# Differential attention units: the scores issued ahead of the weighted values and of both halves of the weights' transposes

### Which function is being tuned?

```python
def block(args):                      # one block of 128 queries
    qi, start = args
    scores = jnp.einsum('bqhcd,bkhcd->bhcqk', qi, kf) * scale      # c: two maps per head
    q_pos = (start + jnp.arange(Q_BLOCK)).astype(jnp.float32)
    dist = jnp.abs(q_pos[:, None] - key_pos[None, :])
    scores = scores - slopes[None, :, None, None, None] * dist
    probs = jax.nn.softmax(scores, axis=-1)
    weights = probs[:, :, 0] - lam * probs[:, :, 1]
    return jnp.einsum('bhqk,bkhd->bqhd', weights, vf)
o = rmsnorm(o, subln_w) * (1.0 - lambda_init)
```

### What does the change do?

On TensorE the scores of every unit are issued first in the step, and the two halves of the transposes follow each other. On ScalarE the exponential of map 1 comes ahead of the outputs and of both copies. On VectorE the pass over map 1 comes ahead of the normalisation of queries and keys, and the pass over map 0 behind the weights.

```diff
                 for u in range(UNITS + 3):
-                    if MERGED <= u < UNITS:
+                    if u < UNITS:
                         scores(u)
                     if u >= 3:
                         weigh_values(u - 3)
                     if 2 <= u < UNITS + 2:
                         transpose_weights(u - 2, 0)
-                    if u < MERGED:
-                        scores(u)
-                    if 2 <= u < UNITS + 2:
                         transpose_weights(u - 2, 1)
                     if u < MERGED:
                         transpose_qk(u + T)
...
                     if u in split_in:
                         split_w(split_in[u])
-                    if 2 <= u < UNITS + 2:
-                        copy_weightsT(u - 2, 0)
+                    if u < UNITS:
+                        exps(u, 1)
                     if u >= 3:
                         outputs(u - 3)
                     if 2 <= u < UNITS + 2:
+                        copy_weightsT(u - 2, 0)
                         copy_weightsT(u - 2, 1)
-                    if u < UNITS:
-                        exps(u, 1)
                     if u < MERGED:
                         high_parts(u + T)
...
                     if u < MERGED:
                         sums(u + T)
+                    if u < UNITS:
+                        neg_scores(u, 1)
                     if u < MERGED:
                         normed(u + T)
                     if u in split_in:
                         split_w(split_in[u])
-                    if u < UNITS:
-                        neg_scores(u, 1)
-                        neg_scores(u, 0)
                     if u >= 1:
                         weights(u - 1)
+                    if u < UNITS:
+                        neg_scores(u, 0)
                     if u < MERGED:
                         low_parts(u + T)
```

### What did one profiled run look like?

One profiled execution on the slowest core, in us unless ns is written; L12 is line 12 of the kernel. 1 busy time (PEld: TensorE's weight loads), 2 busy tenths in 40 slices (PEclk: granted clock), 3 DMA queues, 4 the chain that ended last, 5 costly groups with the idle time before them and its releaser, 6 DMA issues. The chain is left out here.

```text
span 1772.8 us, 21734 instructions
## 1 busy us (share of the span) xinstructions
PE 1509.0 (85%) x7021; PEld 1139.5 (64%) x7021; DVE 1049.6 (59%) x1535; ACT 781.1 (44%) x1343; POOL 362.5 (20%) x415
## 2 busy tenths in 40 slices
PE   5997994899998869876999999957974699999981
PEld 4796654799998758643766766723662566766750
DVE  4551892477776733243677777639345677677654
ACT  4234852355655741123655555512122355555530
POOL 2000001211211000111333443411010233443430
PEclk9998996999999989997999999976997799999995
DMA  5000003101000040266699999938032499999957
GB/s 194 30 21 0 1 1 94 37 1 36 1 1 1 1 190 1 100 278 232 246 364 356 361 356 350 358 136 356 1 121 109 173 357 350 357 367 362 353 210 290
DMA packets 87617, 316.95 MB, mean 179 GB/s; under 512 B 23105, under 2 KB 41195, under 8 KB 60408
## 3 DMA queue, kind: packets, MB, share of 16 engines
q1 hardware_dynamic: 64793, 265.65, 39.6%
q0 software_dynamic: 19296, 33.60, 5.0%
q10 hardware_dynamic: 3456, 16.78, 2.3%
HBM read 298.13 MB, written 54.53 MB: 199 GB/s over the span
## 5 line engine op out<-in xcount | busy, mean ns | idle before, releaser
L88 DVE TENSOR_TENSOR w_lo_e<-w_raw,w_hi_e 128x2048 fp32r<-128x2048 f32 x128 | 292.5, 2293 | 105.5 <-ACT w_hi_e L1690 105.4
L1690 ACT ACTIVATE w_hi_e<-w_raw 128x2048 fp32r<-128x2048 f32 x124 | 237.3, 1921 | 59.2 <-DMA w_raw<-in_expert_w 58.2
L1653 PE MATMUL ps<-w,hiddenT_e 128*128 128x512 f32 x512 | 235.9, 604 | 8.5 <-DVE hiddenT_e L1737 8.5
L1673 PE MATMUL ps<-w_hi_e,xT_hi_e 128*128 128x512 f32 x512 | 206.6, 404 | 0.0
L1673 PE MATMUL ps<-w_hi_e,xT_lo_e 128*128 128x512 f32 x512 | 200.7, 392 | 0.0
L1673 PE MATMUL ps<-w_lo_e,xT_hi_e 128*128 128x512 f32 x512 | 200.3, 391 | 0.0
L1653 PEld LDWEIGHTS ps<-w,hiddenT_e 128*128 128x128 f32 x512 | 98.8, 193 | 109.0 <-issue 104.2
L88 DVE TENSOR_TENSOR xT_lo_e<-ps,xT_hi_e 128x512 fp32r<-128x512 f32 x132 | 85.1, 686 | 87.5 <-ACT xT_hi_e L1696 87.5
L1598 POOL DMA_INDIRECT y_rows<-y_block_e,scatter_rows x64 | 64.9, 1014 | 351.0 <-DVE y_block_e L1742 316.6
L1701 ACT ACTIVATE y_block_e<-ps 128x512 f32<-128x512 f32 x64 | 38.2, 598 | 194.5 <-PE ps L1653 194.5
L888 PE MATMUL ps<-w_qkv_hi,hT_mix_hi 128*128 128x384 f32 x256 | 91.8, 359 | 26.8 <-DVE w_qkv_lo L88 26.8
(11 more groups left out here) (327 smaller groups left out, 2908.2 us busy)
## 6 DMA issues: line engine op xcount, KB each, us to landing
w_raw<-in_expert_w SPq DMA_DIRECT2D x128, 1024.0 KB, 14.0
w<-in_expert_w SPq DMA_DIRECT2D x64, 1024.0 KB, 8.8
h_rows<-h_ffn SPq DMA_DIRECT2D x16, 512.0 KB, 15.1
y_by_token_mix<-y_rows SPq DMA_DIRECT2D x8, 1024.0 KB, 12.4
w_fourier_dft<-fourier_rows SPq DMA_DIRECT2D x4, 2048.0 KB, 25.1
y_by_token<-y_rows ACTq DMA_DIRECT2D x8, 1024.0 KB, 10.1
w_qkv_raw<-in_w_in SPq DMA_DIRECT2D x12, 512.0 KB, 5.4
w_ssd_raw<-in_w_in SPq DMA_DIRECT2D x5, 1024.0 KB, 5.6
```

Of the source, the lines that this page charges most:

```text
L88: return e.tensor_tensor(out=out, in0=a, in1=b, op=op)
L1653: last = nc.tensor.matmul(g.ps[:, 5 + half, :], hT[:, j, :], w2s[:, s, j, half * HALF:(half + 1) * HALF], start=j == 0, stop=j == 1)
L1673: last = nc.tensor.matmul(g.ps[:, s, :], a[:, s, j, :], b[s][:, :, j, :], start=j == 0 and n == 0, stop=j == KT - 1 and n == 2)
L1690: nc.scalar.activation(wh[s][:, n, :, :], raw[:, s, n, :, :], ACT.Copy).then_inc(whr, 1)
```

### How long did it take before?

| what | value |
| --- | --- |
| time, median of 3 | 1773.66 us (1772.59 to 1774.59) |
| the profiled execution: time / span | 1774.64 us / 1772.8 us |
| TensorE matmul busy over the span | 1509.0 us (85%) |
| VectorE / ScalarE busy over the span | 1049.6 us (59%) / 781.1 us (44%) |
| mean granted TensorE clock | 0.925 |
| `neg_scores` pass (L1087), 64 of them | first at 347.6, last at 612.9 us, mean 1.28 us |
| exponential (L971), 64 of them | mean 1.15 us |

### Did it help?

Change in run time: +1.6%.

The changed kernel takes 1802.05 us (median of 4, 1799.75 to 1802.95) against 1773.74 us before: 28.3 us or 1.6% more, a ratio of 1.0158 with a 95% interval of 1.014 to 1.0176. The span of the profiled execution grew from 1772.8 to 1797.9 us.

The account below looks back on a forecast made before the run. TensorE was taken to bound the attention stage; 30 us of new waits in 19 merged units and 5 us in the last head, less perhaps 2, gave +33 us and 1806 us, range 1793 to 1823 us.

Parts of the forecast that it names:

- The bound: Attention stage, merged stretch: TensorE busy 51.33 of 53 us, so its own work sums to the unit, about 9.3 us.
- The 3 per cent: Merged stretch: TensorE's idle time, about 3 per cent, is all that moving the scores can gain.
- The price of the wait: Merged units: second transposes wait for ScalarE's copy until about 5.7 us after the scores' start; TensorE idles about 1.6 us.
- the time of the outputs on ScalarE: Merged units, ScalarE: the outputs take 0.92 us before the copy, which comes at 4.95 us.
- the step from the scores' start to VectorE's pass: Merged units: half the scores, about 1.0 us, and a handoff give 1.35 us.
- The floor: Last head before the change: TensorE waits 0.78 us per transpose pair for the copy, even with ScalarE ready.
- The number of units: Units 2 to 22, less two where splitting the weights holds TensorE: 19 x 1.6 = 30 us.
- The last head: Copy behind the exponential comes 0.6 us later in about 8 units: 5 us, perhaps 2 back through VectorE's order.
- The sum: Whole kernel: merged units and last head together add 33 us, all on the path.
- The faster end: Attention stage: head start removes every wait and ScalarE copies without delay, ending near 1768 us; faster had chance 0.04.
- The slower way: Attention stage: the new gaps could lower the granted clock after each; no size or separate chance given.

### Why the prediction of a slower kernel was right, and where its terms were off

**The main cause.** The change put the two halves of a unit's weight transposes next to each other on TensorE. Both write PSUM bank 4, so the second has to wait until ScalarE has copied the first. Before, the scores ran between them, about 1.9 us of work, and hid the copy. After, TensorE idles 1.03 us in each merged unit, which grows from 9.20 to 10.42 us: 19 x 1.21 = 23 us of the 28.3. It is shown by the opposite: with all the new orders kept and only the second half's transposes sent to another bank, the unit went back to 9.17 us, and the stretch from the first scores to the last unit's to 262.4 us, against 292.7 in the changed kernel and 265.2 before. That kernel took 1764.6 us, against 1772.6 of the kernel before on that chip; most of this lead of 8 us arose behind the attention stage and is unexplained.

The wait can't be dropped, only moved or hidden: each group of four transposes fills all 512 columns of the bank, so the second would write over the first before it is copied. The Trainium skill's "PSUM — Partial Sum Buffer", section "Terms", also has two engines at one bank and quadrant at once as a collision error. No run here shows one.

**The bound: right, but there was nothing to win.** The prediction said that TensorE's own work sums to the unit, about 9.3 us, and that about 3 per cent of idle time could be won. The unit was 9.20 us and TensorE bounded it: 1.03 us of new idle time, and 0.25 us at the end of the first transposes that nothing overlaps any more, less 0.07 elsewhere, are the 1.21 us it grew by. The 3 per cent was a misread average. Its window held idle time of unit 2 and of the wait for split weights; seven steady units, from 421.70 to 486.10 us, are busy for all of their 64.40 us. What the new orders won is 0.6 us in the first two units, and nothing in the steady ones.

**The price of the wait: right in kind, a third too large.** The prediction had the second transposes 1.95 us after the first, the measured distance is 1.63. The term most in error is the time of the outputs on ScalarE, put at 0.92 us by the distance from the outputs to the next copy in the last head of the kernel before. That distance included a wait: the next copy there was the second half's, which needed transposes that had started only 0.25 us after the outputs. The outputs take 0.71 us (407.10 to 407.81). They also begin 3.82 us after the scores, not 4.0, as the weighted values end at 407.07 and the exponential's read at 407.12. Of the chain that leads there, the step from the scores' start to VectorE's pass, put at 1.35 us, is 1.27 (403.28 to 404.55). The floor that the prediction named, 0.78 us of idle time when ScalarE stands ready, came out in full: with TensorE's new order alone the wait is 0.78 us a unit, the unit 10.15 us and the kernel 1791.4 us.

**The number of units: right.** The prediction left out the two units in which splitting the next head's weights holds TensorE; they are 13.04 and 11.47 us against 13.03 and 11.54. TensorE waits there for the copy (1.80 us) in place of the weights (1.89 us).

**The last head: one term too large, one left out.** The prediction gave each of eight units 0.6 us, less 2 us for VectorE's order. It doesn't say where the 0.6 comes from, but it fits its distance of 1.95 us less the 1.38 us of the last head before. Six of them took about 0.25 us more, 1.63 less 1.38, or 1.5 us in all. But it gave nothing to the turn from the merged units to the last head, where two units took 3.4 us more. The first, 1.65 us longer, was not taken apart. In the second, 1.77 us longer, 1.56 us are slower matmuls: the scores take 3.75 us against 3.45, and the 16 matmuls of the weighted values 3.21 us against 1.95. In the kernel before:

```profile
568.89 3.45 PE L911 MATMUL ps<-k_hi_lo_twice,q_hi_over_lo 128*128 128x512 f32 x8 [3.89 <-DVE q_hi_over_lo L1074]
...
572.18 1.95 PE L926 MATMUL ps<-mixed,weightsT 128*128 128x128 f32 x16
```

and in the changed kernel:

```profile
592.40 3.75 PE L911 MATMUL ps<-k_hi_lo_twice,q_hi_over_lo 128*128 128x512 f32 x8 [2.17 <-DVE q_hi_over_lo L1070]
...
595.95 3.21 PE L926 MATMUL ps<-mixed,weightsT 128*128 128x128 f32 x16
```

The slow stretch follows an idle time in both, and covers more of the work after the change. Why it lasts longer there wasn't tested.

**The sum.** 30 us were forecast for the merged units and 23 came; 3 for the last head and nothing for its turn, and 4.9 came; the first two units gave back 0.6. Together 33 forecast, 27.5 measured in the stretch and 28.3 in the time: 1802.05 us against 1806 predicted. That the total is off by 4 us where its main term is off by 7 is luck: the turn that was left out made up part of it.

**The two ways to another end.** The faster end that the prediction named, 1768 us if ScalarE copied without delay, needed what the floor forbade, and idle time in the steady units, of which there was none. The kernel whose transposes have two banks took 1764.6 us, but its steady unit is only 0.03 us shorter than before. The slower way, a clock that falls after each new gap, did not come in the steady merged units: two stretches of seven in the changed kernel show a granted clock of 1.00. It did come where the gap was larger: with VectorE's and ScalarE's orders changed alone the gap is 3.15 us in a unit, the clock falls to 0.50 in each, and the kernel takes 1872.9 us.

### What carries over to other kernels?

Two groups of one engine that share a buffer which another engine must empty want independent work between them, at least as long as the hand-over there and back: here 1.38 us from start to start for a 0.35 us group of transposes. Before moving work forward on an engine whose steady units have no idle time, ask what that work was hiding where it stood. And look at steady units alone: the 3 per cent of idle time in a longer window lay outside them. And where a duration is read as the distance between two starts, look whether the second had a wait of its own; the orders of the engines have to be priced together, since the same two orders cost nothing with one TensorE order and 5 us a unit with another.

### What did the runs show of the hardware?

- A PSUM hand-over took the same time in both places where ScalarE stood ready, the last head of the kernel before and the merged units with TensorE's order changed alone. Four 128x128 transposes, ScalarE's copy of 128x512 (0.60 us) and TensorE's restart take 1.38 us from start to start, of which TensorE stands idle for 0.78 us. The copy starts 0.63 us after the first transpose, and the restart comes 0.75 us after the copy's start.
- The granted clock: an idle time of 1.03 us in each 10.4 us unit left it at 1.00 over two stretches of seven units. Of the two idle times of 1.89 us in the kernel before, at 413.7 and 491.1 us, the first was followed by a clock of 0.50 and the second by 1.00; units 7 and 15 differ by 1.5 us for it. The same happened in the changed kernel with two idle times of 1.80 us, so the length of the idle time alone did not decide. An idle time of 3.15 us in each unit went with 0.50 in every unit.
- The Trainium skill's "TensorE: Matmul & The Clock Gate", section "A second HAM failure mode: psum-queue depth-cycling", tells of a kernel whose frequent small idle times between groups of matmuls made the clock go up and down. The 1.03 us idle times here did not do that in the fourteen units at 1.00; the measurement decides for this size and spacing.
